# A rotated first gather into the routed experts, three moved weight loads, and a tail in smaller pieces

## What was changed

At the entry of the experts, the first gather of a batch moves to the end of the batch before it, and for the first batch ahead of the loop and of the read of the pass count. VectorE makes the positions and the first selection before it makes the count, and the products for the count are signalled apart. The transposes of the second half of the residual are interleaved with the router's products. Three 1 MB loads of the second batch (one of the down weights, two of gate and up) are issued in the attention stage, which other places in memory for three tiles (the split outputs of the mixers, one piece of the gate weights, the transposed residual) make possible. TensorE also gets products of constants whose result nobody reads: 5 between two gate and up quarters, and 8 before it waits for the second half of the down weights. In the tail, the last half of the gate's columns is worked in two pieces of 256, the residual is multiplied by the gain while the rest is still under way, and ScalarE instead of VectorE scales one half of the last rows. The memory layout and the middle of ScalarE's tail are left out below.

```diff
@@ -336,6 +346,16 @@
                 sems[name] = ctx.enter_context(nc.semaphore("s_" + name))
             return sems[name]
 
+        def ssq_of(t, i):
+
+            at = 26 if i == 2 else 20 + 2 * t + i
+            return stat_a[:, at:at + 1]
+
+        def gate_bank(t, lo):
+
+            return 0 if t and lo == 768 else 2 * t + lo // 512
+
...
@@ -417,9 +437,13 @@
             for n in range(K_UNIT, GATE_UNIT):
                 unit(n, n % RING)
             sp.wait_ge(S("ya_out"), NT)
-            sp.dma_start(neg_sb, neg).then_inc(S("ld_neg"), 16)
+            sp.dma_start(neg_sb, neg).then_inc(S("ld_crw"), 16)
             load_down(0, 0, 1, True, (2,))
             for n in range(GATE_UNIT, MERGE_UNIT + RING):
+                if n == GATE_UNIT + 3:
+                    load_down(0, 0, 1, True, (1,))
+                if n == GATE_UNIT + 4:
+                    load_gate_up(0, 0, 1, True, (1,))
                 if n == GATE_UNIT + 6:
                     sp.wait_ge(S("unit_used"), GATE_UNIT + 2)
                     load_gate_up(0, 0, 0, True, (3,))
@@ -432,7 +456,6 @@
             load_gate_up(0, 0, 0, True, (0,))
             unit(37, 37 % RING)
             sp.wait_ge(S("unit_used"), MERGE_UNIT + 1)
-            load_down(0, 0, 1, True, (1,))
             load_gate_up(0, 0, 0, True, (1,))
             unit(38, 38 % RING)
             sp.wait_ge(S("unit_used"), MERGE_UNIT + 2)
@@ -440,6 +463,7 @@
             load_gate_up(0, 0, 0, True, (2,))
             sp.wait_ge(S("unit_used"), OUT_UNIT)
             unit(40, 40 % RING)
+            sp.wait_ge(S("merged"), 3)
             sp.dma_start(wr, router).then_inc(S("ld_wr"), 16)
             sp.wait_ge(S("unit_used"), UNITS - 3)
             load_down(0, 0, 0, True, (0, 1))
@@ -449,12 +473,10 @@
             sp.wait_ge(S(name), value)
             load_gate_up(0, 0, 1, True, (3,))
             sp.wait_ge(S("unit_used"), UNITS)
+            load_gate_up(0, 0, 1, True, (0,))
+            sp.wait_ge(S("logits_out"), 1)
+            load_gate_up(0, 0, 1, True, (2,))
             load_down(0, 0, 1, True, (0,))
-            load_gate_up(0, 0, 1, True, (0,))
-            sp.wait_ge(S("x1_ready"), 3)
-            load_gate_up(0, 0, 1, True, (2,))
-            sp.wait_ge(S("logits_out"), 1)
-            load_gate_up(0, 0, 1, True, (1,))
             sp.wait_ge(S("x1_moved"), 1)
             sp.wait_ge(S("h2_ready"), NT)
             load_down(0, 0, 1, True, (3,))
@@ -480,7 +502,10 @@
             for t in range(NT):
                 for hf in range(2):
                     cols = slice(hf * 512, (hf + 1) * 512)
-                    sp.wait_ge(S("out_ready"), 2 * t + hf + 1)
+                    if t and hf == 0:
+                        sp.wait_ge(S("final_scaled"), 1)
+                    else:
+                        sp.wait_ge(S("out_ready"), 2 * t + hf + (1 - t))
                     sp.dma_start(out[0, t * P:(t + 1) * P, cols], x1[:, t, cols]).then_inc(S("out_stored"), 16)
...
@@ -897,13 +922,17 @@
 
             pe.wait_ge(S("wr_ready"), 1)
             pe.wait_ge(S("x1T_ready"), 2)
+            turn_x1(1, 0)
+            for hf in range(2):
+                for k in range(4 * hf, 4 * hf + 4):
+                    m = mm(ps[:, 4, 0:36], x1T[:, k, 0:P], wr[:, k], start=k == 0, stop=k == KD - 1)
+                if hf == 0:
+                    turn_x1(1, 1)
             for k in range(KD):
-                m = mm(ps[:, 4, 0:36], x1T[:, k, 0:P], wr[:, k], start=k == 0, stop=k == KD - 1)
-            turn_x1(1, 0)
-            turn_x1(1, 1)
-            pe.wait_ge(S("x1T_ready"), 3)
-            pe.wait_ge(S("x1T_kept"), 1)
-            for k in range(KD):
+                if k == 0:
+                    pe.wait_ge(S("x1T_ready"), 3)
+                if k == 4:
+                    pe.wait_ge(S("x1T_kept"), 1)
                 m = mm(ps[:, 5, 0:36], x1T[:, k, P:2 * P], wr[:, k], start=k == 0, stop=k == KD - 1)
             m.then_inc(S("logits_out"), 1)
             pe.wait_ge(S("filled"), 4)
@@ -915,34 +944,35 @@
             chosen = rt[:, :, EG:36]
             mm(ps[:, 6, 0:E], C("before"), chosen[:, 0], start=True, stop=True)
             mm(ps[:, 6, E:2 * E], C("ones"), chosen[:, 0], start=True, stop=False)
-            mm(ps[:, 6, E:2 * E], C("before"), chosen[:, 1], start=False, stop=True)
-            mm(ps[:, 6, 2 * E:3 * E], C("ones"), chosen[:, 0], start=True, stop=False)
-            mm(ps[:, 6, 2 * E:3 * E], C("ones"), chosen[:, 1], start=False, stop=True).then_inc(S("pos_out"), 1)
-
-
-            pe.wait_ge(S("passes_ready"), 1)
-            passes = pe.value_load(npass_i[0:1, 0:1], min_val=1, max_val=NPASS)
+            mm(ps[:, 6, E:2 * E], C("before"), chosen[:, 1], start=False, stop=True).then_inc(S("pos_out"), 1)
+            mm(ps[:, 7, 0:E], C("ones"), chosen[:, 0], start=True, stop=False)
+            mm(ps[:, 7, 0:E], C("ones"), chosen[:, 1], start=False, stop=True).then_inc(S("pos_out"), 1)
+
+
+            def gather(q, j):
+                for k in range(2 * j, 2 * j + 2):
+                    for t in range(NT):
+                        m = mm(ps[:, 4 + j % 2, (k % 2 + 2 * (j // 2)) * P:(k % 2 + 2 * (j // 2) + 1) * P],
+                               h2[:, t, k * P:(k + 1) * P], sel[:, q, t], start=t == 0, stop=t == NT - 1)
+                m.then_inc(S("gath_out"), 1)
+
+            pe.wait_ge(S("h2_ready"), NT)
+            pe.wait_ge(S("sel_ready"), 1)
+            gather(0, 0)
             pe.sem_inc(S("gu_quarter"), 8)
             for name in ("ysb0_ready", "ysb1_ready", "batch_done"):
                 pe.sem_inc(S(name), 1)
-            pe.wait_ge(S("h2_ready"), NT)
+            def keep_busy(bank, count):
+                for _ in range(count):
+                    mm(ps[:, bank, 0:P], C("ones"), C("ones"), start=True, stop=True)
+
+            pe.wait_ge(S("passes_ready"), 1)
+            passes = pe.value_load(npass_i[0:1, 0:1], min_val=1, max_val=NPASS)
             with pe.Fori(0, passes) as b:
                 with pe.Fori(0, NBATCH // 2) as i:
                     for q in range(2):
                         trip = b * (NBATCH // 2) + i
                         done = 2 * trip + q
-                        pe.wait_ge(S("sel_ready"), done + 1)
-
-                        def gather(j):
-                            if j < 2:
-                                pe.wait_ge(S(f"ysb{j}_ready"), done + 1)
-                            else:
-                                pe.wait_ge(S(f"gath{j - 2}_ready"), 2 * done + 1)
-                            for k in range(2 * j, 2 * j + 2):
-                                for t in range(NT):
-                                    m = mm(ps[:, 4 + j % 2, (k % 2 + 2 * (j // 2)) * P:(k % 2 + 2 * (j // 2) + 1) * P],
-                                           h2[:, t, k * P:(k + 1) * P], sel[:, q, t], start=t == 0, stop=t == NT - 1)
-                            m.then_inc(S("gath_out"), 1)
 
                         def gate_up(j):
                             pe.wait_ge(S(f"gu_landed{q}{j}"), 32 * (trip + 1))
@@ -953,14 +983,18 @@
                                            gu_w[q][j][e // 2][:, e % 2, k % 2], start=k == 0, stop=k == KD - 1)
                             m.then_inc(S("gu_quarter"), 1)
 
-                        gather(0)
-                        gather(1)
                         gate_up(0)
-                        gather(2)
+                        pe.wait_ge(S("ysb1_ready"), done + 1)
+                        gather(q, 1)
+                        pe.wait_ge(S("ysb0_ready"), done + 1)
+                        gather(q, 2)
                         gate_up(1)
-                        gather(3)
+                        gather(q, 3)
                         gate_up(2)
+                        keep_busy(4, 5)
                         gate_up(3)
+                        pe.wait_ge(S("sel_ready"), done + 2)
+                        gather(1 - q, 0)
                         pe.wait_ge(S("selw_ready"), done + 1)
                         for t in range(NT):
                             m = tr(ps[:, 7, t * P:(t + 1) * P], selw[:, t])
@@ -970,7 +1004,10 @@
                             m = tr(ps[:, 7, T + f * P:T + (f + 1) * P], act[:, f * P:(f + 1) * P])
                         m.then_inc(S("actT_out"), 1)
                         pe.wait_ge(S("actT_ready"), done + 1)
+                        pe.wait_ge(S("gath0_ready"), 2 * done + 3)
                         for f in range(F // P):
+                            if f:
+                                keep_busy(6, 8)
                             pe.wait_ge(S(f"dn_landed{q}{f}"), 32 * (trip + 1))
                             for hf in range(2):
                                 for e in range(BATCH):
@@ -1009,17 +1046,21 @@
             for t in range(NT):
                 pe.wait_ge(S("h3T_ready"), 2 * t + 2)
                 pe.wait_ge(S("h3T_low"), 2 * t + 2)
-                order = [(j, hf) for j in range(WPG_PIECES) for hf in range(2)]
```

(147 more changed lines are left out.)

## What the kernel has to compute

```python
x = x + merged @ w_out[i]
x = x + hierarchical_moe(rmsnorm(x, norm_moe[i]), w_router_group[i], w_router_expert[i],
                         w_exp_gate[i], w_exp_up[i], w_exp_down[i])
ple_gate = jax.nn.sigmoid(rmsnorm(x, norm_ple[i]) @ w_ple_gate[i])
x = x + ple_gate * (p[i] @ w_ple_proj[i])
return rmsnorm(x, norm_final)
```

## Baseline

| what | before |
|---|---|
| median time, us | 663.75 |
| profiled execution: time, us | 662.18 |
| its span, us | 660.4 |
| TensorE busy, share of the span | 91% |
| VectorE, ScalarE, GpSimd busy | 41%, 34%, 15% |
| mean granted TensorE clock | 0.975 |
| read from memory | 155.00 MB |
| first expert gather starts, us | 426.00 |
| last down-weight load lands, last batch goes on, us | 614.07 |
| gate products of the embedding start, us | 630.22 |

### One profiled run, no edit

How to read it: one execution, slowest core, us unless ns; L and a number is a source line. 1 busy time by engine, 2 the same in 40 slices (tenths; PEclk the granted TensorE clock), 3 DMA queues, 4 the chain that set the end, 5 groups by cost and what they waited for, 6 DMA issues and landing times.

```text
span 660.4 us, 9826 instructions
## 1 busy us (share of the span) xinstructions
PE 601.7 (91%) x4074; PEld 452.4 (69%) x4074; DVE 267.6 (41%) x434; ACT 224.9 (34%) x340; POOL 99.2 (15%) x81
## 2 busy tenths in 40 slices
PE   6999999899999999999999999799999977777895
PEld 5887789688888999988888988434443332232374
DVE  4259862733524544477652573511111111100273
ACT  2522324123302533446466643411211201100474
POOL 1000051231205100024546900000000000000000
PEclk9999999999999999999999999899999998878898
DMA  8533110100033857516152999999999999999901
GB/s 312 220 122 134 65 64 2 28 37 1 1 128 109 304 174 284 187 65 255 65 193 78 415 380 372 420 388 424 420 421 423 421 422 422 423 422 421 399 3 65
DMA packets 23077, 156.57 MB, mean 237 GB/s; under 512 B 2689, under 2 KB 2817, under 8 KB 4609
## 3 DMA queue, kind: packets, MB, share of 16 engines
q1 hardware_dynamic: 23040, 156.06, 59.8%
HBM read 155.00 MB, written 1.05 MB: 236 GB/s over the span
## 4 chain that ended last, share of the span: by engine, by line
PE 59%; SPq 16%; DVE 10%; DMA 6%; POOL 3%; issue 3%; ACT 2%; DVEq 0%; PEldq 0%; ACTq 0%
SPq L402 10%; PE ps L511 7%; SPq L410 5%; PE ps L773 5%; PE ps L807 5%; PE ps L764 4%; DMA mem_high<-wd 4%; PE ps L578 4%; PE ps L493 4%; PE ps L1022 3%; PE ps L952 3%; PE ps L893 3%; PE ps L644 3%; PE ps L660 2%; DMA mem_low<-stream 2%
## 5 line engine op out<-in xcount | busy, mean ns | idle before, releaser
L1035 ACT ACTIVATE mem_low<-ps 128x512 f32<-128x512 f32 (+1 forms) x94 | 52.4, 587 | 151.9 <-PE ps L644 39.0
L1365 POOL TENSOR_TENSOR part<-mem_low,part 128x512 fp32r<-128x512 f32 x40 | 56.0, 1400 | 135.5 <-ACT part L1035 133.2
L952 PE MATMUL ps<-mem_low,mem_high 128*32 128x512 f32 x512 | 63.8, 625 | 10.3 <-DMA mem_low<-wgu 10.3
L807 PE MATMUL ps<-part 128*128 128x256 f32 x384 | 50.7, 287 | 0.8 <-ACT mem_high L1035 0.8
L1035 ACT ACTIVATE mem_high<-ps 128x512 f32<-128x512 f32 (+2 forms) x41 | 21.1, 514 | 79.5 <-PE ps L977 35.6
L807 PEld LDWEIGHTS ps<-part 128*128 128x128 f32 x384 | 47.3, 192 | 1.1 <-issue 1.0
L578 PE MATMUL ps<-mem_high,mem_low 128*128 128x256 f32 x192 | 45.8, 383 | 1.7 <-DVE mem_low L1484 1.7
L1035 ACT ACTIVATE part<-mem_low 128x2048 fp32r<-128x2048 f32 x22 | 41.9, 1906 | 13.3 <-DMA mem_low<-stream 8.9
L943 PEld LDWEIGHTS ps<-mem_high 128*128 128x128 f32 x256 | 32.1, 197 | 19.8 <-issue 19.8
L1358 POOL TENSOR_TENSOR mem_low<-mem_low,mem_high 128x512 f32<-128x512 f32 x20 | 23.8, 1204 | 124.3 <-ACT mem_low L1035 109.6
L511 PE MATMUL ps<-mem_high,mem_low 128*128 128x256 f32 x192 | 42.3, 378 | 0.0
(11 more groups left out here) (256 smaller groups left out, 908.5 us busy)
## 6 DMA issues: line engine op xcount, KB each, us to landing
mem_low<-wgu SPq DMA_DIRECT2D x64, 1024.0 KB, 24.3
mem_low<-stream SPq DMA_DIRECT2D x41, 1024.0 KB, 5.0
mem_high<-wd SPq DMA_DIRECT2D x16, 1024.0 KB, 25.9
mem_low<-wd SPq DMA_DIRECT2D x16, 1024.0 KB, 22.6
mem_low<-wpg SPq DMA_DIRECT2D x4, 1024.0 KB, 25.9
mem_high<-crw SPq DMA_DIRECT2D x1, 1280.0 KB, 15.1
mem_low<-xT SPq DMA_DIRECT2D x4, 256.0 KB, 4.2
mem_low<-xtok SPq DMA_DIRECT2D x1, 1024.0 KB, 5.3
```

The lines of the kernel that those rows point to most:

```text
L807: m = mm(ps[:, 6, c * T:(c + 1) * T], w_parts[part_slot(n)][wp][:, k, c * P:(c + 1) * P], hT_parts[hp][:, k], start=k + p == 0, stop=k == ...
L952: m = mm(ps[e * SLOTS:(e + 1) * SLOTS, 6], hg[:, k, e * SLOTS:(e + 1) * SLOTS], gu_w[q][j][e // 2][:, e % 2, k % 2], start=k == 0, stop=k ...
L1035: return A(o, i, ACT.Copy, scale=scale)
L1365: ins = Pg.tensor_tensor(low[:, cs], whole[:, cs], high[:, cs].bitcast(F32), ALU.subtract)
```

## Measured

About level: a run takes 0.37% more time than it did.

The changed kernel takes 665.37 us (median of 21 runs, 663.48 to 667.42), the kernel before 662.84 us on the same occasions (21 runs, 661.23 to 665.04). The ratio is 1.0037, with a 95% interval from 1.0027 to 1.0047: slower by 2.5 us, where 658.7 us was forecast.

The account below looks back on a forecast made before the run. The DMA engines were taken to bound the kernel from the expert loop's entry to the last down weights. Gains of 2.8 (entry), 1.4 (last batch) and 0.8 us (tail) sum to 5.0 us: 658.7 us, range 656.0 to 661.6.

Parts of the forecast that it names:

- The gain from the warm last batch: In the last batch's down products, constant products fill the wait for weights and keep the clock up: a gain of 1.4 us.
- The entry: At the expert loop's entry, an earlier first gate and up quarter starts the reloads earlier, reaching the end in full: 2.8 us.
- The three early loads: Three megabytes loaded in the attention stage, 7.5 us of transfer, bring little by themselves but make room for an earlier loop.
- The way to the other side: In the attention stage, early loads delay weights TensorE needs, costing up to 7.5 us: 666.3 us; chance of slower 0.05.
- The tail: After the experts, two engines share the last scalings and the last gate operations have half the columns: 0.8 us gained.

## Looking back

### Why the prediction was wrong

**The step that failed.** I had the transfers bound the expert stage throughout, looked at the constant products only where they fill the last batch's wait, and booked them as a gain of 1.4 us. Their cost in all eight batches was left out, put at nothing without a reason. A batch gets 3.29 us of them, 26.3 us in all, and TensorE had waited for transfers only 18.7 us in the whole stage. TensorE became the bound: in the changed kernel it waits for no transfer from 424 to 627 us, and from the start of its first gate and up quarter to the end of the last batch the stage takes 198.5 us, before 192.0 and without the constants 191.8.

**The main cause, shown.** With the constants taken out of the changed kernel and nothing else, it took 660.02 instead of 665.37 us, and TensorE waited 15.7 us for transfers again. With only the five constants ahead of the last gate and up quarter taken out, it took 660.36 us: the other eight, 15.8 us in all, cost nothing, and TensorE still waited 5.6 us for transfers. So the price is not in proportion to the constants. They are free up to a point and paid behind it.

**Why the same constants cost nothing in the kernel before.** Added there, they left the time as it was (663.38 against 662.89 us). Two things pay for constants: the waits that they take the place of, and the clock, as some of the products that follow a wait run at the lower clock (the last down products took 3.56 us after a wait, 1.92 with the constants in its place). In the kernel before that is 18.7 us of waits and 6.9 us of TensorE's busy time (26.3 us of constants raised it by 19.4), which leaves 0.7 us of 26.3 to pay; 0.5 was measured. In the rotated loop the profile without constants has 15.7 us of waits, and three groups of 16 products after a wait take 3.19, 3.26 and 3.57 us instead of 1.92, 4.3 us in all. That leaves an estimate of 6.3 us to pay; 5.35 was measured. Both sums are from one profile of each kernel. The waits all lie behind 539 us: in the first four batches the constants filled nothing, they only made TensorE later, and the waits of the last four shrank by it.

**The gain from the warm last batch, 1.4 us.** Not shown. The down products of the last batch are at the upper clock with and without the constants (1.92 us in the profiles of both), and the run that keeps the eight ahead of the wait is no faster than the run that keeps none. Without constants the wait ahead of them was 1.15 us, in the kernel before 2.32.

**The entry, 2.8 us.** That an earlier first quarter starts the reloads earlier was right. Without the constants the first reload was issued at 428.42 instead of 431.54 us, 3.1 us earlier. That it reaches the end in full is seen in one profile and not in another: the last down products began 3.1 us earlier (611.00 against 614.07), but with the masks moved by 8 bytes as well only 1.4 us (612.69) for a reload 2.9 us earlier. That 3.1 is so near to 2.8 is in part luck. I had the 3.33 us ahead of the first quarter hold the gathers and the read of the pass count. The row holds the gathers alone; the read is the wait of 2.96 us in front of them, and it left the path too:

```profile
426.00 3.33 PE L943 MATMUL ps<-mem_high 128*128 128x128 f32 x16 [2.96 <-issue]
```

So the first quarter began 4.6 us earlier (424.73 against 429.33), and 1.5 us went back, as it took 3.64 instead of 2.14 us at the lower clock, the loss that I had allowed for without pricing it. In the profiled run of the changed kernel only 0.4 us was left. It was 1.7 us later than the run without constants before any of the code in which they differ (first load after the first mixer at 253.63 against 251.96 us), and another 1.0 us went on the products ahead of the first quarter, which ran at the lower clock there (the first gather took 2.06 us, without the constants 1.24).

The first of these two is for the most part chance. Page "TensorE: Matmul & The Clock Gate" of the Trainium skill, section "Part 1", says that the same kernel can have a different number of slow products at its start from one run to the next. The traces show the like in the middle of the kernel: the changed kernel and three variants of it whose code differs only behind 250 us (without constants, with eight of them kept, and with the loads back) show the granted clock from 130 to 138 us at 0.79 in two profiles and at 1.00 in the other two, and the two that fell are some 1.3 us later at the end of the first mixer (253.6 and 253.3 against 252.0 and 252.4).

**The three early loads.** I wrote that they bring little by themselves and only make room for an earlier start. They do make room: with them back at their old places and the constants out, the kernel took 661.98 instead of 660.02 us, and the DMA share from 425 to 430 us was 1.03 instead of 0.71. Although its first reload was issued 1.8 us earlier than in the kernel before (429.77 against 431.54), the last down weights landed 1.2 us later (615.3 against 614.1). So in these profiles an earlier start of the stream was worth nothing with the loads in the queue, and the two parts can't be priced one by one. The way to the other side that I named, that they hold up the attention stage, did not happen: the merge products end at 388.7 us against 386.9, no more than the 1.9 us that was already lost by 254 us.

**The rotated loop, which I took as free.** A batch that waits for no transfer takes TensorE 20.97 us in the rotated loop and 20.72 in the kernel before. That is hidden behind the transfers without the constants. Where TensorE is the bound it is 2.0 us over eight batches, an estimate from these two durations; no run separates it.

**The layout, which I did not look at.** The memory in front of the masks grew by six columns. GpSimd's products with the masks went from 1204 to 1379 ns, and an addition on VectorE that runs beside them from 741 to 915 ns. With the masks moved by 8 bytes both went back, and the time fell from 665.37 to 663.88 us with constants and from 660.02 to 658.97 us without. Each pair of intervals overlaps. Runs at the same mean granted clock differ by 0.8 us (means of 664.4 and 663.6 at 0.991 or more) and 1.0 us (666.8 and 665.8 at 0.988 or less), so about 1 us is the likely cost. The Trainium skill, page "SBUF — State Buffer", section "Who interferes with whom", says that a VectorE instruction with two inputs in that on-chip memory contends with a GpSimd instruction that reads it. The trace agrees in this: the VectorE addition, none of whose operands had moved, is lengthened by 174 ns where GpSimd's products are lengthened by 175.

**The tail, 0.8 us.** From the end of the last batch to the end of the span it was 39.1 us before and 38.9 after: 0.2 us. The end after TensorE's last product shrank from 7.8 to 7.3 us, but the gate's products took 22.7 instead of 22.3 us. In both kernels ScalarE loads a function table between the last sigmoid and the last square (1.28 us). In the kernel before VectorE's product and sum took longer than that; with half the columns they no longer do, and the square waits behind the load:

```profile
658.02 1.28 ACT L1380 ACT_TABLE_LOAD   x1
658.57 0.42 DVE L1812 TENSOR_TENSOR mem_high<-mem_high,mem_low 128x256 f32<-128x256 f32 x1
659.55 0.42 ACT L1373 ACTIVATE mem_high<-mem_high 128x256 f32<-128x256 f32 x1
```

VectorE is done at 658.99 us, and the square starts 0.56 us later; in the kernel before it started 0.1 us after VectorE (654.82 and 654.91).

**The sum.** Entry and tail were forecast at 3.6 us together; without the constants the kernel is 2.9 us faster than before, with the masks moved as well 3.9. That sum came out near the forecast with the tail at 0.2 us and not 0.8, and with early loads that count for more than I gave them. The constants, forecast at a gain of 1.4 us, cost 5.35.

### What to carry to other kernels

Work that is put in to fill waits is paid for once it exceeds what it can take the place of, over all iterations. Add up an engine's waits for transfers over the whole stage in the trace, add what its products after those waits lose at the lower clock, and set the filler's total beside it; the wait of the last iteration says nothing on that. In a stage where two engines are within a tenth of each other, test the filler by itself. Here TensorE needed 8 x 20.97 = 168 us and the reloads some 179 us (72 loads of 1 MB at 422 GB/s, an estimate), and eight times 3.54 us of constants turned that round. Taking out five of thirteen constant products a batch gave back all of the 5 us, and the rest of the change was worth 2.9 us.

### What was not expected of the hardware

A product of 128 x 512 floats on GpSimd took 1379 ns instead of 1204 when the block that its mask is read from was moved, and 1203 again with the masks 8 bytes further on. A VectorE addition beside it followed, 741, 915 and 741 ns, though none of its operands had moved. The other input of the products had not moved either.

Constant products can pay for a part of themselves through the clock: in the kernel before, 26.3 us of them raised TensorE's busy time by 19.4 us only (621.1 against 601.7). Over 550 to 600 us the granted clock was 1.00 with them and 0.87 without.
